# Hybrid RWKV-7 / chunk attention / MoE layer: scores as 64-row products, level updates by predicated copies, products in the router's waits

**Trace summary.** How to read it: one execution, slowest core, us unless ns; L and a number is a source line. 1 busy time by engine, 2 the same in 40 slices (tenths; PEclk the granted TensorE clock), 3 DMA queues, 4 the chain that set the end, 5 groups by cost and what they waited for, 6 DMA issues and landing times.

```text
span 860.1 us, 11304 instructions
## 1 busy us (share of the span) xinstructions
PE 756.6 (88%) x4606; PEld 537.6 (63%) x4606; DVE 345.1 (40%) x636; ACT 296.9 (35%) x537; POOL 142.9 (17%) x160
## 2 busy tenths in 40 slices
PE   3999999998999899899989994999988779776994
PEld 3877778955677687786864473655545335333783
DVE  3323453377455666665331155112111111133456
ACT  6322334067473663744420120011101000033465
POOL 3000010254351621513200001011111110000000
PEclk9999999999999999999999995999999899896997
DMA  8233333020000000002056574799999999996001
GB/s 286 85 98 98 99 98 98 2 65 11 1 1 2 1 1 1 1 2 99 1 226 271 218 314 174 301 423 417 421 420 420 420 419 421 412 379 248 1 25 73
DMA packets 41446, 151.60 MB, mean 176 GB/s; under 512 B 5937, under 2 KB 19889, under 8 KB 28337
## 3 DMA queue, kind: packets, MB, share of 16 engines
q1 hardware_dynamic: 36784, 142.39, 42.0%
q0 software_dynamic: 4608, 8.46, 2.6%
HBM read 146.67 MB, written 12.62 MB: 185 GB/s over the span
## 4 chain that ended last, share of the span: by engine, by line
PE 57%; DMA 12%; DVE 10%; ACT 8%; SPq 7%; issue 5%; DVEq 0%; POOL 0%; POOLq 0%; ACTq 0%
PE psum L1480 11%; PE psum L1714 7%; DMA arena<-w_in 7%; PE psum L1633 6%; SPq L586 5%; PE psum L1583 3%; PE psum L1730 3%; PE psum L1476 3%; DMA arena<-p_in 3%; PE psum L1592 2%; ACT L787 2%; PE psum L1778 2%; PE psum L1793 2%; PE psum L1663 2%; SPq L592 2%
## 5 line engine op out<-in xcount | busy, mean ns | idle before, releaser
L1714 PE MATMUL psum<-arena 128*64 128x256 f32 x1024 | 123.4, 403 | 22.6 <-DMA arena<-w_in 21.7
L1480 PE MATMUL psum<-parts 128*128 128x512 f32 x528 | 126.3, 398 | 3.5 <-DVE parts L1133 2.2
L1714 PEld LDWEIGHTS psum<-arena 128*64 128x64 f32 x1024 | 77.4, 146 | 73.8 <-DMA arena<-w_in 28.8
L1480 PEld LDWEIGHTS psum<-parts 128*128 128x128 f32 x528 | 99.8, 190 | 29.0 <-issue 8.4
L732 POOL TENSOR_TENSOR arena<-arena 128x512 f32<-128x512 f32 x40 | 54.9, 1374 | 91.5 <-issue 69.6
L978 ACT ACTIVATE arena<-psum,arena 128x256 f32<-128x256 f32 x16 | 7.6, 474 | 170.0 <-PE psum L1714 170.0
L1730 PE MATMUL psum<-arena 128*64 128x512 f32 x256 | 58.5, 598 | 7.6 <-ACT arena L980 7.6
L1323 DVE SCALAR_TENSOR_TENSOR arena<-psum,arena 128x256 f32<-128x256 f32 x16 | 7.7, 484 | 141.9 <-ACT arena L978 141.9
L1633 PE MATMUL psum<-arena 128*128 128x512 f32 x128 | 56.5, 593 | 2.3 <-DMA arena<-w_out_in 2.3
L1128 DVE TENSOR_TENSOR parts<-arena,parts 128x2048 fp32r<-128x2048 f32 x13 | 30.0, 2311 | 59.5 <-ACT parts L850 59.4
L1200 DVE TENSOR_TENSOR arena<-psum,arena 128x512 f32<-128x512 f32 x40 | 27.5, 689 | 52.7 <-PE psum L1592 44.6
(11 more groups left out here) (252 smaller groups left out, 1176.2 us busy)
## 6 DMA issues: line engine op xcount, KB each, us to landing
arena<-w_in SPq DMA_DIRECT2D x64, 1024.0 KB, 24.6
arena<-w2e_in SPq DMA_DIRECT2D x32, 1024.0 KB, 24.9
arena<-w_in_in SPq DMA_DIRECT2D x13, 1024.0 KB, 5.6
arena<-w_out_in SPq DMA_DIRECT2D x2, 2048.0 KB, 7.8
arena<-gate_w_in SPq DMA_DIRECT2D x4, 1024.0 KB, 18.4
arena<-y_rows SPq DMA_DIRECT2D x8, 512.0 KB, 7.2
arena<-x_in SPq DMA_DIRECT2D x4, 512.0 KB, 4.9
arena<-bias_in SPq DMA_DIRECT2D x8, 256.0 KB, 2.8
```

Source lines behind the costliest of these rows:

```text
L1480: ins = pe.matmul(zb, w[:, n % 2, k, c:c + P], h[:, k, :], start=first, stop=last)
L1714: ins = pe.matmul(bank(2 + s)[64 * e:64 * e + 64, m * DE:(m + 1) * DE], x_slot_t[s][:, k, 64 * e:64 * e + 64], sb[w][:, e, k, :], start=(k ...
```

**Timings so far.**

| stretch, us | what runs | length | PE | DVE | ACT | GpSimd | clock | DMA share |
|---|---|---|---|---|---|---|---|---|
| 0 to 173.4 | norm, input projection | 173.40 | 156.73 | 67.93 | 58.81 | 16.06 | 0.99 | 0.33 |
| 173.4 to 219.4 | attention | 46.00 | 41.52 | 31.74 | 32.19 | 20.92 | 1.00 | 0.12 |
| 219.4 to 272.8 | RWKV pair 0 | 53.40 | 49.91 | 30.75 | 30.33 | 19.77 | 1.00 | 0.00 |
| 272.8 to 331.1 | RWKV pair 1 | 58.30 | 54.11 | 37.05 | 34.28 | 18.80 | 1.00 | 0.01 |
| 331.1 to 440 | RWKV pairs 2, 3 | 108.90 | 102.25 | 62.66 | 57.18 | 32.14 | 1.00 | 0.08 |
| 440 to 505 | last recurrence, output projection | 65.00 | 61.98 | 11.32 | 10.05 | 0.52 | 1.00 | 0.65 |
| 516.8 to 536.6 | routing, gather of rows | 19.80 | 7.35 | 12.36 | 1.59 | 4.15 | 0.50 | 0.46 |
| 536.6 to 780 | experts | 243.40 | 205.06 | 46.24 | 31.63 | 30.50 | 0.93 | 0.96 |
| 780 to 860.1 | gated tail | 80.10 | 65.98 | 38.84 | 37.75 | 0.00 | 0.88 | 0.22 |

**Reference program.**

```python
def rwkv7_recurrence(r, decay, k, v, a, b):          # 8 heads x 64, per time step
        sa = jnp.einsum('bhij,bhj->bhi', state, a_t)
        state = (state * w_t[:, :, None, :] + sa[..., None] * b_t[:, :, None, :]
                 + v_t[..., None] * k_t[:, :, None, :])
        y_t = jnp.einsum('bhij,bhj->bhi', state, r_t)
...
def chunk_band_attention(q, k, v, rel_bias):          # per 64-frame chunk, 8 heads x 64
        s = jnp.einsum('bqhd,bkhd->bhqk', qc, kb).astype(jnp.float32) * scale + bias
        pr = jax.nn.softmax(s, axis=-1).astype(vb.dtype)
        return jnp.einsum('bhqk,bkhd->bqhd', pr, vb)
...
def reference(...):
        z = rms_norm(h, norm_mix_w[i]) @ w_in[i]
        h = h + jnp.concatenate([y_rwkv, y_att], axis=-1) @ w_out[i]
        h = h + hierarchical_moe(rms_norm(h, norm_ffn_w[i]), ...)   # top-1 group, top-2 of its 8 experts
        gate = jax.nn.sigmoid(rms_norm(h, norm_ple_w[i]) @ ple_gate_w[i] + ple_gate_b[i])
        h = h + gate * (p[i] @ ple_proj_w[i])
    return rms_norm(h, final_norm_w)
```

**Patch.** Attention: the queries of two heads share one tile, and the score product of each head takes its own 64 rows, in a new order of units (two heads of a pair alternate) with four score banks. One DVE operation adds the bias, negates and takes the minimum; the exponential undoes the sign. DVE evacuates the transposes of the odd units. RWKV: the score products take 64 rows per head, without the padded copies that GpSimd made, into two banks per tile and two sets of banks. The level products use the unmasked scores, and DVE copies only the masked part of the result over the inverse with a predicated copy; GpSimd writes the identity ahead. The cross products move behind the first product of level one. The chunk products take 64 rows. Five 128x512 products into an unread bank are put into each of two waits of the router. The diff, cut to its core (long removed blocks are cut too):

```diff
-        within = grid(88, NT, 4 * P)
-        across = grid(96, NT, 4 * P)
-        m_level = [grid(104, 8, P), grid(108, 8, P)]
+        chunk_scores = grid(88, NT, 2, 2, 2, P)
...
-        bk_chunk = grid(124, NT, 2, 2 * P)
+        bk_rows = grid(124, NT, 2 * P)
...
-        r_dec = [grid(178, T), grid(158, T)]
-        ar_head = grid(160, NT, 4 * P)
-        a_dec = grid(168, T)
+        ar_dec = [grid(160, NT, 2, P), grid(176, NT, 2, P)]
...
-            return [(h, i) for h in range(NH) for i in range(NT)]
+            return [(2 * pr + par, i) for pr in range(NP) for i in range(NT) for par in range(2)]
+        def att_score_bank(u):
+            return bank((0, 4)[(u // 2) % 2] + u % 2)
...
-            return const[:, K_LEVEL + l * P:K_LEVEL + (l + 1) * P]
+            return const[:, K_LEVEL + l * P:K_LEVEL + (l + 1) * P].bitcast(U32)
...
+        B_SIDE, K_SIDE, A_ROW, R_ROW = 0, 1, 0, 1
+        def score_bank(t, h):
+            return bank((6, 2)[t % 2] + h)
+        def score(t, h, kind, x):
+            return chunk_scores[:, t, h, kind, x, :]
...
-            return within.rearrange("p n (h x t) -> p n h x t", h=2, x=2)[:, 2 * s:2 * s + 2, :, 0, :]
+            return chunk_scores[:, 2 * s:2 * s + 2, :, B_SIDE, A_ROW, :]
+        def tiled(ap):
+            return ap.rearrange("p (n t) -> p n t", n=NT)
+        def chunk(c):
+            x = c % 2
+            return c // 2, slice(C * x, C * x + C), x, slice(c // 2 * P, (c // 2 + 1) * P)
...
-                if k == NSLOT - 1:
-                    pool.wait_ge(unit_in_used, prep)
-                    pool.wait_ge(rt_ready, prep + 1)
...
-                pool.wait_ge(within_ready, NT * (p + 1))
-                for l in range(1, LV + 1):
-                    m = LV * p + l - 1
...
+                for s in range(2):
+                    if p:
+                        pool.wait_ge(w_mm, 2 * (p - 1) + s + 1)
+                    else:
+                        pool.wait_ge(att_pv, NP)
+                    copy(mats(t_inv_t)(s), ident.unsqueeze(1).to_broadcast([P, 4, P])).then_inc(eye_ready, 1)
+                    pool.wait_ge(eye_ready, 2 * p + s + 1)
+                slot(1, p + 1 if p + 1 < NP else None)
...
-                act.wait_ge(att_max, u + 1)
-                act.activation(prob[:, u % PROBS, 0:n], prob[:, u % PROBS, 0:n], ACT.Exp, bias=nmax[:, u:u + 1],
+                act.wait_ge(att_s_read, u + 1)
+                act.activation(prob[:, u % PROBS, 0:n], prob[:, u % PROBS, 0:n], ACT.Exp, scale=-1.0, bias=nmax[:, u:u + 1],
...
-                act.activation(prob_t[:, (h // 2) % 2, h % 2, pt_col(i, 0):pt_col(i, i) + P], bank(6 + u % 2)[:, 0:P * (i + 1)], ACT.Copy).then_inc(att_pt, 1)
+                act.activation(prob_t[:, (h // 2) % 2, 0, pt_col(i, 0):pt_col(i, i) + P], bank(6)[:, 0:P * (i + 1)], ACT.Copy).then_inc(att_pt[0], 1)
...
-                if LAG <= step < 4 * NH + LAG:
+                if LAG <= step < 4 * NH + LAG and (step - LAG) % 2 == 0:
...
-                    act.activation(bk_chunk[0:64, t, 0, :], b[0:64, 2 * P:4 * P], ACT.Copy)
-                    act.activation(bk_chunk[64:128, t, 1, :], b[64:128, 2 * P:4 * P], ACT.Copy).then_inc(tok_ready, 1)
-                for s in range(2):
...
+                    act.activation(bk_rows[:, t, :], b[:, 2 * P:4 * P], ACT.Copy).then_inc(tok_ready, 1)
+                act.wait_ge(tr_mm, 2 * LV * p + 1)
+                act.activation(mats(t_inv)(0), bank(4).rearrange("p (m t) -> p m t", t=P), ACT.Copy).then_inc(tt_ready, 1)
...
+                        if l == 1 and s == 1:
+                            act.wait_ge(g_mm, p + 1)
+                            act.activation(rhs[:, :, :, HD:P], bank(6).rearrange("p (n h d) -> p n h d", n=NT, h=2), ACT.Copy).then_inc(ga_ready, 1)
+                            act.wait_ge(tr_mm, 2 * LV * p + 2)
+                            act.activation(mats(t_inv)(1), bank(5).rearrange("p (m t) -> p m t", t=P), ACT.Copy).then_inc(tt_ready, 1)
...
-                for s in range(2):
-                    act.wait_ge(q_mm, 2 * p + s + 1)
-                    act.activation(step_add[:, 4 * s:4 * s + 4, :], bank(s).rearrange("p (c i) -> p c i", i=P), ACT.Copy).then_inc(q_ready, 1)
+                for x in range(2):
+                    act.wait_ge(q_mm, 2 * p + x + 1)
+                    act.activation(step_add[:, x::2, :], bank(x).rearrange("p (c i) -> p c i", i=P), ACT.Copy).then_inc(q_ready, 1)
...
-                        dve.tensor_tensor(r_dec[q % 2], r, dec, ALU.mult).then_inc(rt_ready, 1)
+                        dve.tensor_tensor(ar_dec[q % 2][:, :, R_ROW, :], tiled(r), tiled(dec), ALU.mult).then_inc(rt_ready, 1)
...
-                        dve.wait_ge(ar_ready, 4 * q)
                         dve.wait_ge(decay_ready, 4 * q + 2)
-                        dve.scalar_tensor_tensor(out=a_dec, in0=kkn, scalar=-1.0, in1=cum_x, op0=ALU.mult, op1=ALU.mult).then_inc(at_ready, 1)
+                        dve.scalar_tensor_tensor(out=ar_dec[q % 2][:, :, A_ROW, :], in0=tiled(kkn), scalar=-1.0, in1=tiled(cum_x), op0=ALU.mult, op1=ALU.mult).then_inc(at_ready, 1)
...
-                    h = 2 * (what - 14)
-                    dve.tensor_scalar(q_head[0:64, h, :], zb[0:64, :], HD ** -0.5, None, ALU.mult)
-                    dve.tensor_scalar(q_head[64:128, h + 1, :], zb[64:128, :], HD ** -0.5, None, ALU.mult).then_inc(z_dve, 1)
+                    dve.tensor_scalar(q_pair[:, what - 14, :], zb, HD ** -0.5, None, ALU.mult).then_inc(z_dve, 1)
...
-                dve.tensor_tensor(prob[:, u % PROBS, 0:n], bank(4 + u % 2)[:, 0:n], bias_w[:, h % 4, T - n:T], ALU.add).then_inc(att_s_read, 1)
-                dve.wait_ge(att_s_read, u + 1)
-                dve.tensor_reduce(nmax[:, u:u + 1], prob[:, u % PROBS, 0:n], AX.X, ALU.max, negate=True).then_inc(att_max, 1)
+                dve.tensor_tensor_reduce(out=prob[:, u % PROBS, 0:n], in0=att_score_bank(u)[:, 0:n], in1=bias_w[:, h % 4, T - n:T], scale=-1.0, scalar=-NEG * 1e8,
+                                         op0=ALU.add, op1=ALU.min, accum_out=nmax[:, u:u + 1]).then_inc(att_s_read, 1)
+            def evac_t(u):
+                h, i = units()[u]
+                if u % 8 == 1 and u >= 16:
...
+                dve.wait_ge(att_tr, u + 1)
+                dve.tensor_copy(prob_t[:, (h // 2) % 2, 1, pt_col(i, 0):pt_col(i, i) + P], bank(7)[:, 0:P * (i + 1)]).then_inc(att_pt[1], 1)
...
-            for step in range(4 * NH + 1):
+            for step in range(4 * NH + LAG + 1):
...
-                if step >= 1:
+                if 1 <= step < 4 * NH + 1:
                     invert(step - 1)
+                if step >= LAG + 1 and (step - LAG - 1) % 2 == 1:
+                    evac_t(step - LAG - 1)
...
-                    dve.wait_ge(s1_mm, NT * p + t + 1)
-                    dve.tensor_tensor(within[:, t, :].rearrange("p (h n) -> p h n", h=2), bank(6).rearrange("p (h n) -> p h n", h=2), mask_2h, ALU.mult).then_inc(within_ready, 1)
-                    dve.wait_ge(s2_mm, NT * p + t + 1)
...
+                    for h in range(2):
+                        dve.wait_ge(score_mm[h], NT * p + t + 1)
+                        dve.tensor_tensor(chunk_scores[:, t, h].rearrange("p k x t -> p k (x t)"), score_bank(t, h).rearrange("p (k n) -> p k n", k=2), mask_2h, ALU.mult).then_inc(score_ready[h], 1)
...
-                    dve.wait_ge(within_ready, NT * p + t + 1)
-                    chain(dve.tensor_tensor(heads4(mats(t_inv_t)(s)), n_of(s), over(level_mask(0)), ALU.mult))
-                    dve.tensor_tensor(heads4(mats(t_inv_t)(s)), heads4(mats(t_inv_t)(s)), over(ident), ALU.add).then_inc(tt_init, 1)
+                    for h in range(2):
+                        dve.wait_ge(score_ready[h], NT * p + t + 1)
+                    dve.wait_ge(eye_ready, 2 * p + s + 1)
+                    dve.copy_predicated(heads4(mats(t_inv_t)(s)), over(level_mask(0)), n_of(s)).then_inc(tt_init, 1)
...
-                        dve.tensor_tensor(dst, bank(2 + s).rearrange("p (m t) -> p m t", t=P), dst, ALU.add).then_inc(t_ready, 1)
+                        dve.copy_predicated(dst, level_mask(l).unsqueeze(1).to_broadcast([P, 4, P]), bank(2 + s).rearrange("p (m t) -> p m t", t=P)).then_inc(t_ready, 1)
...
-                dve.tensor_tensor(r_eff, bank(2), r_dec[p % 2], ALU.add).then_inc(rp_ready, 1)
-                for s in range(2):
-                    dve.wait_ge(mc_mm, 2 * p + s + 1)
...
+                dve.tensor_tensor(tiled(r_eff), tiled(bank(2)), ar_dec[p % 2][:, :, R_ROW, :], ALU.add).then_inc(rp_ready, 1)
+                for x in range(2):
+                    dve.wait_ge(mc_mm, 2 * p + x + 1)
+                    for c in range(x, NC, 2):
+                        t, rows, x, cols = chunk(c)
                         ins = dve.scalar_tensor_tensor(out=step_mat[:, c, :], in0=ident, scalar=d_end[p % 2][:, c:c + 1],
```

(144 more changed lines are left out.)

12 lines of the change are left out of this document (2 added, 10 removed).

**Predicted.** The expert stage moves data 96% of its time, paced by freed buffers, so whatever comes earlier ends earlier: 864.4 - 7 (attention) - 27 (RWKV) - 3 (routing) = 827 us, forecast 828, range 808 to 848.

**Effect.** Change in run time: -3.2%.

The kernel after takes 836.29 us (median of four runs, 835.15 to 837.15), beside 863.99 us of the kernel before: a ratio of 0.9683, 95% interval 0.9651 to 0.9716, or 27.7 us less. The forecast was 828 us, with a range of 808 to 848. The profiled execution has a span of 833.8 us, 26.3 us less than the 860.1 us of before.

The account below looks back on a forecast made before the run.

Parts of the forecast that it names:

- The condition on the row halves: Score and chunk products: 64-row products should overlap if different rows run side by side; if not, about 845 us.
- Attention, 7 us: Attention, 46.0 us: separate maximum and half of ACT's evacuation weight go, score products become 64-row pairs; 7 us off.
- RWKV, 27 us of the sum (7.5 us a pair): RWKV's four pairs: 7.5 us off each, 30 us in all, less 3 us for the last pair.
- The start of a pair, 3.5 us: RWKV, first score to first level product, 12.9 us: less DVE work, cross products later, half-wide scores; 3.5 us off.
- The chunk products, 2.5 us: RWKV chunk products, 1.98 us and then 3.56 us, would halve if different rows run side by side; 2.5 us a pair.
- DVE passes beside GpSimd's masks, 1.5 us: RWKV: DVE passes no longer run beside GpSimd masks; 1.5 us off a pair.
- The last pair: RWKV's last pair: 3 us struck off the gain, since the w_out transfer then ends the wait.
- The routing, 3 us: Routing, granted clock 0.50: kept up by idle products, the 3.64 us and 8.50 us groups shrink; 3 us off.
- the five products fit each wait: Router's waits: five idle products, 4.3 us at full clock, fit into each wait.
- The strongest way to the other side: No row overlap, predicated copies +14 us, idle products delay routing 4 us: near 870 us; slower by over 0.5%: 0.04.

**Why the prediction was right in direction and range, and where a term missed.**

The main cause of the 27.7 us is that products over 64 rows of the array run two at a time when they lie on different rows. With all the 64-row products put on rows 0 to 63 and nothing else changed, the kernel took 859.5 us beside 866.5 us of the kernel before: a ratio of 0.993 instead of 0.968, so 21 us of the gain hang on it. Sharing rows, the four score products of an RWKV token tile took 1.73 us; on different rows they take 1.06 us, and 0.19 us of that is the change from 128-row work, so the overlap is complete (0.87 us is half of 1.73 us). All these products also wrote different banks in every run, so whether that is needed is not shown. The Trainium skill says in "TensorEngine Tiling (Array Packing)", section Tiling Modes, that different tiles can execute weight loads and matmuls in parallel. The traces agree.

The forecast took 36 us off, to 828 us; 27.7 us came. RWKV and the routing gave less than their terms, and a loss of 2 us was not in the sum.

- **The condition on the row halves** ("should overlap if different rows run side by side"), taken from column halves of the kernel before (eight 64-column products in 0.87 us, eight full ones in 1.98 us), was right. Without it the forecast was 845 us, which leaves 19 us to the rest of the change. With shared rows only 6 us were left (ratio 0.993), and RWKV took 218.8 us, more than the 217.0 us of the kernel before.
- **Attention, 7 us:** right, 7.2 us. The fused DVE pass costs 479 ns, as much as the addition alone. With bias and maximum as two DVE passes again attention took 46.5 us instead of 38.6 us, with the 64-row products on shared rows 44.2 us (1.3 and 1.6 us of that are a lower clock in its last products). With that taken off, the one costs 6.6 us and the other 4.0 us of the 7.2 us, so both parts were needed. What the evacuations moved from ACT to DVE brought, which the term also counted, is not shown.
- **RWKV, 27 us of the sum (7.5 us a pair): the step that missed; it gave 17.5 us.** A pair in the middle shrank from 58.3 to 52.9 us, 5.4 us.
  - **The start of a pair, 3.5 us, gave 1.3 us** (14.92 us to 13.59 us from the first score product to the end of level one's first products). The forecast halved the products and took nothing for changing between 64-row and 128-row work. That costs 0.19 us in a tile's score products and 0.15 us in its transposes, four times a pair, 1.4 us. With the change made half as often (two tiles' products, then two tiles' transposes) RWKV took 2.1 us less. The Trainium skill says in "TensorEngine Tiling (Array Packing)", section Tiling Modes, that changing the tiling mode drains TensorE. The traces agree, though they show only the time and not the drain. The rest, 0.8 us, is put down to order, which no run tested: the forecast let the cross products run beside the opening of level one, but the second half of that level waits behind all of it, cross products (1.75 us), then two copies of ACT one after the other (0.60 and 0.50 us).
  - **The chunk products, 2.5 us, gave 2.1 us.** Their own time falls further (5.5 to 2.9 us), but the sixteen of them that ran behind the first eight had hidden eight DVE passes (2.15 us) that hold the next pair's start. Now these are a wait.
  - **DVE passes beside GpSimd's masks, 1.5 us, gave 2.0 us** in the middle of a pair. With GpSimd's forty mask passes put back where nobody waits for them, two DVE passes went from 0.50 and 0.70 us to 1.62 and 1.65 us, and the kernel was 7 us slower. The Trainium skill says in "SBUF — State Buffer", section Who interferes with whom, that a DVE instruction with two SBUF inputs contends with a GpSimd instruction that reads SBUF. The traces agree for the second pass, which reads two tensors of SBUF; the first reads one tensor and a scalar per row, and was stretched as well.
  - **The last pair**, from whose 7.5 us the forecast struck off 3 us, gave 1.9 us: it counts only to the release of the transfer of w_out (the output projection's weights), and the chunk products lie behind that, inside its 7.9 us (7.8 us after). The first pair gave 4.7 us.
- **The routing, 3 us, gave 1.4 us up to the second expert.** Without the ten idle products in the router's waits the first expert product came just as soon after the router's first transposes (31.03 and 31.00 us), and the first expert's products took 8.5 us instead of 7.1 us. That "the five products fit each wait" was worked out at full clock. The clock granted while the products for the slot numbers ahead of the second five ran was 0.59, and 0.68 over the five themselves, so they took 6.5 us instead of 4.3 us and overran the gather of the expert's rows by 1.6 us. With three of them the first expert came 0.8 us sooner.
- **Not in the sum: 2 us lost at the output projection.** The sum let every microsecond won ahead of it arrive at the end. But the transfer of w_out still takes 7.8 us, and PE, with less to do, now stood still for 4.8 us of it, before for 2.3 us; the clock was granted at 0.57 when it went on, and the first six products took 4.91 us instead of 2.84 us. With four idle products in that wait they took 2.58 us, so work in the wait prevents the loss. That the longer standstill alone causes it is not shown: with the 64-row products on shared rows PE stood still for only 2.4 us and the first six still took 4.46 us.
- **The strongest way to the other side** named row halves that don't overlap, predicated copies from PSUM at twice an addition, and idle products that delay the routing by 4 us. The row halves overlapped; the copies took 733 ns beside 689 ns, 1.8 us over the forty; the idle products overran by 1.6 us.

The sum by what was measured: 7.2 (attention), 17.5 (RWKV), less 1.9 (projection), plus 0.5 (transposes and logits) and 1.4 (first expert) is 24.7 us at the second expert; 26.3 us at the end of the traced execution, 27.7 us between the medians. The 1.7 us behind the second expert's start go with the idle products: that stretch is 309.2 us long in the kernel before and in the kernel without them, 307.6 us in the kernel after. By what path is not shown.

**What to carry to other kernels.**

Zero padding that makes a 64-row product a 128-row one costs half of TensorE in these products where two of them could lie on different rows (and, as in every run here, different banks); running them side by side was worth 21 us here. Group the 64-row products so that the array changes shape seldom, and look at once at what the shorter products used to hide: here eight DVE passes, two ACT copies and a transfer. A faster engine stands still longer at the same transfer (4.8 us instead of 2.3 us here) and may come back at half clock, so a wait that did not matter before can start to cost.

**What the runs showed of the hardware that was not expected.**

- A change from 128-row transposes to 64-row products cost 0.19 us in the products, and one back 0.15 us in the transposes. Going back and forth between the two 64-row halves cost nothing: a second tile's four products straight behind the first's took 0.87 us (1.93 us for both, 1.06 us for the first), half of the 1.73 us that four products on shared rows took.
- The same waits of attention ended in different clocks in different executions: in the last group of value products, 2.40 us in the profiled execution of the kernel after and in that of the kernel with four idle products in the w_out wait, 3.82 us with GpSimd's masks put back, 4.54 us without the idle products and with two tiles' products ahead of two tiles' transposes. Up to that group these five kernels have the same instructions. So a single trace moves by up to 2.1 us there, and the effects above are read from stage lengths, in attention with that group taken off.
- The output projection's first six products ran slow in six profiled executions (4.42 to 5.49 us) and at full clock in two: with idle products in the wait ahead of them (2.58 us) and in the kernel before (2.84 us). The length of the standstill does not separate them. PE stood still for 4.6 to 4.9 us in five of the slow ones, but for 2.4 us in the one with the 64-row products on shared rows (4.46 us), where it was busy for 5.7 us of the wait. In the kernel before it stood still for 2.3 us and was busy for 5.7 us too, and the granted clock stayed at 1.00. The busy time there was in 128-row chunk products, in the slow one in 64-row ones; whether that decides it or the moment does is not shown.
